# Sums of squares of a decoder trunk's last stage, done beside the gate products instead of between them

## What was changed

The norms `nsum 2`, `ysum 0` and `ysum 1` leave `FLOW` and go, in pieces, into the gate products of chunks 0, 1 and 2 (`BESIDE`). TensorE sums a quarter of the squares after each of the columns 2 to 5, ScalarE squares ahead of the sigmoids of columns 1 to 4 and takes the root ahead of that of column 7, and VectorE does two scalings after each of the columns 8 to 15. Of the final norm of the last chunk (`ysum 2`) three quarters of the squares and sums are done within its own gate product, as its columns come; the last quarter, the root and the scaling follow it. What is computed stays the same.

```diff
--- before.py
+++ after.py
@@ -1496,9 +1496,9 @@
     h_in = [sig(f"h_in{i}", 16) for i in range(3)]
     y_out = [sig(f"y_out{i}", 16) for i in range(3)]
     e_in = sig("e_in", 16)
-    FLOW = (("out", 0), ("out", 1), ("nsum", 0), ("out", 2), ("nsum", 1), ("pg", 0), ("nsum", 2), ("pg", 1), ("ysum", 0), ("pg", 2),
-            ("ysum", 1), ("ysum", 2))
-    SUMS = {s: k for k, s in enumerate(f for f in FLOW if f[0] in ("nsum", "ysum"))}
+    FLOW = (("out", 0), ("out", 1), ("nsum", 0), ("out", 2), ("nsum", 1), ("pg", 0), ("pg", 1), ("pg", 2))
+    BESIDE = {0: ("nsum", 2), 1: ("ysum", 0), 2: ("ysum", 1)}
+    SUMS = {("nsum", 0): 0, ("nsum", 1): 1, ("nsum", 2): 2, ("ysum", 0): 3, ("ysum", 1): 4, ("ysum", 2): 5}
     PRODS = {s: 16 * k for k, s in enumerate(f for f in FLOW if f[0] in ("out", "pg"))}
     HELD = {16 * PRODS[f] // 16 + oc: (f, oc) for f in PRODS for oc in range(16)}
 
@@ -1559,34 +1559,42 @@
                     ins = pe.matmul(ps[:, 4 + e % 2, 0:n], wple[:, c, oc * 128:(oc + 1) * 128], pTb[:, c, t0:t0 + n], start=(c == 0),
                                     stop=(c == 1))
                 ins.then_inc(*mm.mark("ple", ci, oc))
-
-    def pe_fsum(kind, ci):
+                if 2 <= oc < 6:
+                    pe_fsum(*BESIDE[ci], oc - 2)
+                if ci == 2 and oc in (7, 11, 15):
+                    pe_fsum("ysum", 2, (oc - 7) // 4)
+
+    def pe_fsum(kind, ci, p):
         t0, n = TOK[ci]
         s = SUMS[kind, ci]
-        for p in range(4):
-            pe.wait_ge(*ac.at("fsq", s, p))
-            if p == 0 and s >= 2:
-                pe.wait_ge(*ac.at("frs", s - 2))
-            for c in range(4):
-                ins = pe.matmul(ps[:, 6 + s % 2, 0:n], onesb[:], fsq[p % 2][:, c, 0:n], start=(p == 0 and c == 0),
-                                stop=(p == 3 and c == 3))
-            ins.then_inc(*mm.mark("fsum", s, p))
+        pe.wait_ge(*ac.at("fsq", s, p))
+        if p == 0 and s >= 2:
+            pe.wait_ge(*ac.at("frs", s - 2))
+        for c in range(4):
+            ins = pe.matmul(ps[:, 6 + s % 2, 0:n], onesb[:], fsq[p % 2][:, c, 0:n], start=(p == 0 and c == 0),
+                            stop=(p == 3 and c == 3))
+        ins.then_inc(*mm.mark("fsum", s, p))
 
     def pe_fin():
         for kind, ci in FLOW:
             if kind in ("out", "pg"):
                 pe_prod(kind, ci)
             else:
-                pe_fsum(kind, ci)
-
-    def act_fsum(kind, ci):
+                for p in range(4):
+                    pe_fsum(kind, ci, p)
+        pe_fsum("ysum", 2, 3)
+
+    def act_square(kind, ci, p):
         t0, n = TOK[ci]
         s = SUMS[kind, ci]
-        for p in range(4):
-            act.wait_ge(*vd.at("h" if kind == "nsum" else "h2", ci, 4 * p + 3))
-            if s > 0 or p >= 2:
-                act.wait_ge(*mm.at("fsum", *((s, p - 2) if p >= 2 else (s - 1, p + 2))))
-            act_step(("fsq", s, p), fsq[p % 2][:, :, 0:n], hT[ci][:, 4 * p:4 * p + 4, :], AF.Square)
+        act.wait_ge(*vd.at("h" if kind == "nsum" else "h2", ci, 4 * p + 3))
+        if s > 0 or p >= 2:
+            act.wait_ge(*mm.at("fsum", *((s, p - 2) if p >= 2 else (s - 1, p + 2))))
+        act_step(("fsq", s, p), fsq[p % 2][:, :, 0:n], hT[ci][:, 4 * p:4 * p + 4, :], AF.Square)
+
+    def act_root(kind, ci):
+        t0, n = TOK[ci]
+        s = SUMS[kind, ci]
         act.wait_ge(*mm.at("fsum", s, 3))
         if s >= 2:
             act.wait_ge(*vd.at("rs_used", s - 2))
@@ -1600,12 +1608,22 @@
             if kind == "pg":
                 for oc in range(16):
                     e = 16 * ci + oc
+                    if 1 <= oc < 5:
+                        act_square(*BESIDE[ci], oc - 1)
+                    if oc == 7:
+                        act_root(*BESIDE[ci])
+                    if ci == 2 and oc in (6, 10, 14):
+                        act_square("ysum", 2, (oc - 6) // 4)
                     act.wait_ge(*mm.at("pg", ci, oc))
                     if e >= 3:
                         act.wait_ge(*vd.at("h2", (e - 3) // 16, (e - 3) % 16))
                     act_step(("sig", ci, oc), fsg[e % 3][:, 0:n], ps[:, (PRODS["pg", ci] + oc) % 4, 0:n], AF.Sigmoid)
-            elif kind in ("nsum", "ysum"):
-                act_fsum(kind, ci)
+            elif kind == "nsum":
+                for p in range(4):
+                    act_square(kind, ci, p)
+                act_root(kind, ci)
+        act_square("ysum", 2, 3)
+        act_root("ysum", 2)
 
     def dve_out(ci):
         t0, n = TOK[ci]
@@ -1616,19 +1634,21 @@
             hv = hT[ci][:, oc, :]
             dve.tensor_tensor(out=hv, in0=ps[:, (PRODS["out", ci] + oc) % 4, 0:n], in1=hv, op=ALU.add).then_inc(*vd.mark("h", ci, oc))
 
-    def dve_scale(kind, ci):
+    def dve_scale(kind, ci, c0=0, c1=16):
         t0, n = TOK[ci]
         s = SUMS[kind, ci]
-        dve.wait_ge(*ac.at("frs", s))
-        if kind == "nsum":
+        if c0 == 0:
+            dve.wait_ge(*ac.at("frs", s))
+        if c0 == 0 and kind == "nsum":
             dve.wait_ge(*mm.at("out", ci, 15))
-        for c in range(16):
+        for c in range(c0, c1):
             hv = hT[ci][:, c, :]
             out = feat(c)[:, t0:t0 + n] if kind == "nsum" else hv
             g = (gple if kind == "nsum" else gfin)[:, c:c + 1]
             ins = dve.scalar_tensor_tensor(out=out, in0=hv, scalar=g, in1=frs[s % 2][:, 0:n], op0=ALU.mult, op1=ALU.mult)
             ins.then_inc(*(vd.mark("y", ci, c) if kind == "ysum" else vd.mark("u2", ci)))
-        vd.also("rs_used", s)
+        if c1 == 16:
+            vd.also("rs_used", s)
 
     def dve_pg(ci):
         t0, n = TOK[ci]
@@ -1641,6 +1661,8 @@
             dve.tensor_tensor(out=sg, in0=ps[:, 4 + e % 2, 0:n], in1=sg, op=ALU.mult).then_inc(*vd.mark("emb", ci, oc))
             dve.wait_ge(*vd.at("emb", ci, oc))
             dve.tensor_tensor(out=hv, in0=sg, in1=hv, op=ALU.add).then_inc(*vd.mark("h2", ci, oc))
+            if oc >= 8:
+                dve_scale(*BESIDE[ci], 2 * oc - 16, 2 * oc - 14)
 
     def dve_fin():
         for kind, ci in FLOW:
@@ -1650,6 +1672,7 @@
                 dve_pg(ci)
             else:
                 dve_scale(kind, ci)
+        dve_scale("ysum", 2)
 
     sp_att()
     sp_fin()
```

## What the kernel has to compute

```python
def rms_norm(x, g):
    xf = x.astype(jnp.float32)
    y = xf * lax.rsqrt(jnp.mean(xf * xf, axis=-1, keepdims=True) + EPS)
    return (y * g.astype(jnp.float32)).astype(x.dtype)
...
    h = h + jnp.concatenate([o_att, o_conv], axis=-1) @ w_out      # "out"
    gate = jax.nn.sigmoid(rms_norm(h, g_ple) @ w_pg)               # "nsum", then "pg"
    h = h + gate * (p_l @ w_ple)
...
y_prompt = rms_norm(h_p, g_final)                                  # "ysum"
```

## The kernel as it stood

| | us |
|---|---|
| median of 3 runs | 1681.98 |
| lowest, highest run | 1655.39, 1724.43 |
| profiled execution, own time | 1642.6 |
| its span on the slowest core (core 1) | 1641.6 |
| spans, cores 0 to 3 | 1635.0, 1641.6, 1629.4, 1639.1 |
| spans, cores 4 to 7 | 1584.1, 1574.5, 1581.1, 1595.3 |
| TensorE busy, slowest core | 1275.7 (78%) |
| VectorE busy | 636.1 (39%) |
| ScalarE busy | 557.5 (34%) |

### One profiled run, no edit

How to read it: one execution, slowest core, us unless ns; L and a number is a source line. 1 busy time by engine, 2 the same in 40 slices (tenths; PEclk the granted TensorE clock), 3 DMA queues, 4 the chain that set the end, 5 groups by cost and what they waited for, 6 DMA issues and landing times.

```text
span 1641.6 us, 29804 instructions; the slowest of 8 cores (1574.5 to 1641.6 us)
## 1 busy us (share of the span) xinstructions
PE 1275.7 (78%) x10455; PEld 770.0 (47%) x10455; DVE 636.1 (39%) x1528; ACT 557.5 (34%) x1180; POOL 360.8 (22%) x393
## 2 busy tenths in 40 slices
PE   1468899996759989687888858796856299999985
PEld 0244344564547875354444434343432166655552
DVE  0324400120000003566666647574753432343545
ACT  2225322311112222355555435454533400113133
POOL 0000233431213323132334323242331200000000
PEclk9877789998979999889999989998977599999997
DMA  9655578999997995645566363645453990290013
GB/s 216 197 136 157 112 143 167 204 166 144 158 131 134 176 164 98 113 70 104 93 105 115 68 116 51 120 80 95 72 100 76 195 246 17 32 174 1 1 70 137
DMA packets 111512, 195.05 MB, mean 119 GB/s; under 512 B 22148, under 2 KB 62088, under 8 KB 105352
## 3 DMA queue, kind: packets, MB, share of 16 engines
q0 software_dynamic: 43936, 116.94, 44.5%
q1 hardware_dynamic: 67432, 76.21, 17.6%
HBM read 278.58 MB, written 28.30 MB: 187 GB/s over the span
## 4 chain that ended last, share of the span: by engine, by line
PE 52%; DMA 13%; DVE 11%; issue 8%; SPq 7%; ACT 6%; another core or an unknown queue 1%; POOL 1%; DVEq 0%; ACTq 0%; POOLq 0%
PE ps L473 18%; PE ps L1548 12%; SPq L433 5%; PE ps L1089 4%; PE ps L1124 4%; DMA scr_gates<-gst 4%; DMA scr_g<-gT 4%; PE ps L1025 3%; PE ps L1050 3%; DMA stk<-scr_g 2%; DMA xb<-x_norm 2%; PE ps L1402 2%; DVE nm L1216 2%; DVE uT L723 2%; PE ps L1061 1%
## 5 line engine op out<-in xcount | busy, mean ns | idle before, releaser
L473 PE MATMUL ps<-uT,wb 128*128 128x342 bf16 (+5 forms) x1536 | 258.4, 329 | 72.1 <-ACT gst L287 39.0
L1216 DVE TENSOR_REDUCE nm<-ps 128x1 f32<-128x1024 f32 (+3 forms) x192 | 191.3, 998 | 129.3 <-PE ps L1025 51.0
L473 PEld LDWEIGHTS ps<-uT,wb 128*128 128x128 bf16 x1536 | 146.5, 103 | 173.1 <-issue 99.0
L287 ACT ACTIVATE pb<-ps,nm 128x1024 bf16<-128x1024 f32 (+3 forms) x192 | 179.5, 935 | 114.4 <-DVE nm L1216 65.1
L449 POOL DMA_INDIRECT kc<-cache_kT,idx x128 | 127.5, 996 | 263.5 <-PE ps L524 187.0
L1089 PE MATMUL ps<-uT,wb 128*128 128x512 bf16 (+1 forms) x768 | 156.2, 342 | 18.8 <-DVE cT L1317 7.3
L977 POOL DMA_INDIRECT vc<-cache_v,idx x128 | 122.8, 959 | 184.2 <-PE ps L1104 111.1
L797 DVE COPY sS<-ps 128x32 f32<-128x32 f32 x64 | 12.3, 192 | 384.9 <-PE ps L524 384.9
L287 ACT ACTIVATE aT<-ps 128x512 bf16<-128x512 f32 (+1 forms) x160 | 91.8, 574 | 196.4 <-PE ps L1050 141.2
L1548 PE MATMUL ps<-oT,wf 128*128 128x342 bf16 (+1 forms) x768 | 128.8, 310 | 1.7 <-DVE oT L1492 1.2
L1548 PE MATMUL ps<-gcT,wf 128*128 128x342 bf16 (+1 forms) x768 | 128.6, 310 | 0.0
(11 more groups left out here) (187 smaller groups left out, 1670.0 us busy)
## 6 DMA issues: line engine op xcount, KB each, us to landing
wb<-w_in_sl POOLq DMA_DIRECT2D x28, 1024.0 KB, 16.8
wf<-w_out_sl POOLq DMA_DIRECT2D x8, 1024.0 KB, 17.5
wf<-w_pg_sl POOLq DMA_DIRECT2D x8, 1024.0 KB, 15.3
stk<-scr_g SPq DMA_DIRECT2D x48, 142.0 KB
xb<-x_norm SPq DMA_DIRECT2D x8, 764.0 KB, 32.4
xb<-x_norm SPq DMA_DIRECT2D x8, 684.0 KB, 10.6
hT<-x_tok SPq DMA_DIRECT2D x8, 684.0 KB, 29.1
o_yT<-hT SPq DMA_DIRECT2D x8, 684.0 KB, 3.5
```

The source lines that it names most:

```text
L287: act.activation(out=out, in_=in_, func=func, **kw).then_inc(*ac.mark(*key))
L473: ins = pe.matmul(ps[0:rows, bank(g), 0:n], lhs(c), rhs(c), start=(c == 0), stop=(c == kc_ - 1))
L1216: dve.tensor_reduce(out=nm[:, u % 2, m, p:p + 1], in_=score_view(s, w), axis=AX.X, op=ALU.max, negate=True).then_inc(*vd.mark("nm", s))
```

## On the chip

Faster: a run takes 1.5% less time than it did.

| | before | after |
|---|---|---|
| median of 20 runs, us | 1652.83 | 1630.17 |
| lowest, highest run | 1632.71, 1724.43 | 1613.25, 1718.46 |
| ratio of undisturbed runs, after to before | | 0.9851, 95% interval 0.9815 to 0.9887 |
| profiled execution, own time | 1642.6 | 1648.79 |

The ratio is 1.5% less time, 24.6 us of 1652.83, between 18.7 and 30.6 us; the two medians are 22.7 us apart. In some executions the cores of one die ran at a lower granted clock (0.79 to 0.80 beside 0.91 to 0.92 in the slowest of the kernel after) and took longer, and the ratio leaves such executions out. The profiled execution of after was slower than that of before although its last stage was shorter: its slowest core, core 3, came late to the first gate product (its first sigmoid at 1495.6 us against 1462.5), and nothing ahead of that is changed. So the stage is compared, core by core, not the span.

A forecast was written before the change was run, and what follows sets the result against it. Where the change acts, TensorE at full granted clock was taken to bound the kernel. Savings of 11.5 + 10.8 + 10.1 less 8.8 of added sums gave 23.6 us, off a median of 1682: 1658 us, within 1627 to 1684.

The forecast's parts named there:

- The seams: Between the gate products of chunks 0, 1 and 2: TensorE loses 11.5 and 10.8 us, which the change takes away.
- It falls on every core alike: Whole last stage: the summed saving of 23.6 us was taken to be the same on every core.
- The tail: From the last gate product's end to the kernel's end: 27.8 us falls to some 17.7, saving 10.1 us.
- The sums within the products: On TensorE inside the gate products: three whole sums and three quarters of a fourth add 8.8 us.
- The root on ScalarE: At column 7: about 3.6 us with a table load on either side, hidden by four PSUM buffers of 2.6 us each.
- VectorE's work beside a column: Second half of each gate product: 2.17 us of VectorE work in a column's 2.62 us, close but inside.
- the strongest way to a slower kernel: VectorE in 24 columns: waits push it over 3.6 us each; at 4.4 the kernel ends at about 1701 us.

## Review

### Why the prediction was right

The prediction was 23.6 us less, 1.4%; measured were 1.5% (0.9851, 0.9815 to 0.9887), 24.6 us, a change within 2%, to which it had given 0.76. The time of 1630.17 us lies in its range of 1627 to 1684, but only 3 us above the lower end. The absolute number, 1658, was 28 us too high, because it started from a median of 1682 us over three runs, and the kernel before has a median of 1652.83 over twenty. That the time lies in the range all the same is luck, owed to the width of the range and not to the working.

**The main cause.** TensorE, which paces the gate products of the last stage, no longer waits between them for the serial chain of squares, root and scaling, and behind the last product stands one norm instead of two. From the first sigmoid to the end of the core the stage went from 176.7 to 150.5 us (medians of eight cores). By parts: chunk 1's product with the seam ahead of it from 53.4 to 44.3 us, chunk 2's from 54.4 to 45.4, the tail from 28.3 to 18.0, and chunk 0's product up from 40.5 to 42.8, as it now holds the sums of a norm. With the first seam alone put back into the changed kernel the stage took 160.0 us, 9.5 more, 9.2 of it from the products. With both last norms put back behind the last product it took 158.1 us, 7.6 more. The second seam was not put back alone; what is left for it of the 26.2 us is 9.1.

**The seams, the stops of TensorE between two gate products, forecast at 11.5 and 10.8 us lost, the same on every core.** Right on core 1, which was read: 53.4 and 52.7 us for products of 41.9. The second was undersized for five of the eight cores, where chunk 2's part was 54.4 us. This is the term that was mis-sized, by 1.7 us, and the step that failed is "It falls on every core alike". On those five cores the column behind the second wait ran at a lower granted clock, as here on core 2 in the kernel before:

```profile
1564.02 4.56 PE ps L1548 x16
```

On core 1 the lower clock came earlier in the same seam, in the sums, and was gone before the second wait:

```profile
1566.89 1.31 PE ps L1571 x4
...
1579.73 2.33 PE ps L1548 x16
```

A quarter of the sums took 1.31 us there, where 0.76 is the time at full clock. TensorE's wait for VectorE behind it was 2.31 us, and 3.52 on core 2: part of the slow work filled time in which TensorE would have waited.

**The clock, which the prediction did not name.** It put all of the 11.5 and 10.8 us down to the chain; as measured totals of core 1 they held the clock's part too. When matmuls whose results nobody reads filled TensorE's waiting time at both seams of the kernel before, the granted clock around the seams of core 1 was 1.00 where it had been 0.92 and 0.82, and chunk 1's part fell from 53.4 to 51.8 us and chunk 2's from 54.4 to 51.7. So 4.3 us of what the seams cost are clock, and the rest is waiting. A column of 16 matmuls of 341 moving columns at 4.56 us is 285 ns each, at 2.33 us 146 ns: the two levels of 1.2 and 2.4 GHz. The Trainium skill, TensorE: Matmul & The Clock Gate, Part 1, puts it so: "the default state is throttled, and activity releases the throttle." By that rule the trace agrees: matmuls that computed nothing of use were enough to keep the clock at 1.00.

**The tail, forecast 10.1 us shorter.** Measured 10.3. The forecast's list of what remains (its terms add up to 17.1 us and not 17.2, which changes nothing) held almost item by item: sigmoid 0.47, two VectorE operations, square 1.35, a quarter of the sums 0.76, table load and root 2.34, one scaling of 7.84 us and a store of 3.3 made, with the handoffs between them, 18.0 us, against 17.7 forecast. The pieces are unequal. With all squares and sums of the last chunk put back behind its product the stage took 152.0 us instead of 150.5, so their place within it brings 1.0 to 1.5 us net; with the norm of chunk 1 put back there as well it took 158.1, so that one brings about 6.

**The sums within the products, forecast at 8.8 us.** Measured 2.3 in chunk 0 (42.8 - 40.5), 2.4 in chunk 1 (44.3 - 41.9) and 3.5 in chunk 2 (45.4 - 41.9), 8.2 in all. The last of the three quarters in chunk 2 stands behind the last column and ran while ScalarE and VectorE finished that column, so it cost nothing.

**The root on ScalarE, forecast at about 3.6 us and hidden behind four product buffers.** Right: 3.73 us from the first table load to the next sigmoid, and behind the entry to the first gate product TensorE showed no wait in the products. The Trainium skill, ScalarE: Activation LUTs, What ACT_TABLE_LOAD costs, states about 1283 ns for the load and 2.66 us in all for a switch to another set. Here the load was 1.28 us, which agrees, but the operation ahead of the load back to the sigmoid's table ended 0.02 us before it and the next one started 0.01 us behind it, so the switch took 1.3 us and not 2.66; the measurement decides.

**VectorE's work beside a column in the second half of each product, forecast at 2.17 of the column's 2.62 us.** Right: two operations of 0.52 us and two scalings in 1.05 are 2.1 us, gating came every 2.62 us, with about 0.5 us idle ahead of it. This was also the strongest way to a slower kernel, and it has a real edge. With the 16 scalings in one block after column 8 and all else as changed, each product stalled 2.4 us on the two embedding buffers, the clock was lower behind 16 of 24 such stalls, and the stage took 161.5 instead of 150.5 us: 11 of the 26 us would have been lost.

The whole kernel's interval of 18.7 to 30.6 us holds the stage's 26.2 and the prediction's 23.6 alike; it doesn't tell them apart, the stage times do.

### What to carry to other kernels

Where an engine that paces a stage stops at a seam for work of other engines, price the seam as the time from product to product less the bare product, and the repair as that less what the moved work costs on the pacing engine. Cut the moved work into pieces that fit, with the engine's regular work, into one step of the pacing engine; a block longer than the buffers cover brings a stall back, here one of 2.4 us per product. Read a seam's cost on all cores and not on one, as the clock behind a stall differs from core to core.

### What the runs showed of the hardware beyond expectation

A stall of TensorE often costs more than itself: behind stalls of 2.3 to 3.6 us the next column of 16 matmuls took 3.13 to 4.56 us in many places, instead of 2.33. Behind every one of the 21 stalls of 3.5 to 3.6 us (13 at the seams of the kernel before, 8 with the first seam put back) it was slow. Behind the shorter ones it depends on the core: at the entry to the first gate product, which neither kernel changes, all cores stall 2.3 us, and six of eight cores of the kernel before and five of eight of the kernel after lost nothing more, the others 1.7 us. That alone sets core 1 of the kernel after at 152.1 us where the median is 150.5.
